# A two-layer hybrid decoder trunk on one core: small columns loaded from SyncE, dilated heads merged inside the attention loop, contiguous operands for two sets of transposes

## The chip, the cores and the metric

The kernel runs on one core of a Trainium2 chip as one launch. The metric is device microseconds of that core for the whole launch, as the median of several executions. Four engines compute: TensorE (PE in the rows, with its weight loads as PEld), VectorE (DVE), ScalarE (ACT) and GpSimd (POOL). SyncE (SP) only issues DMAs; ScalarE issues some too. Each engine works through its own instructions in order, and engines wait for each other on semaphores.

## The reference

256 tokens of width 1024 go through two layers and a final RMSNorm, all in f32. In each layer a conditioning vector `c` gives shift, scale and gate by `silu(c) @ w + b`, once for the token mixer and once for the experts.

```python
for l in range(DEPTH):                                   # DEPTH = 2
    shift, scale, gate = adaln(c, ada_mix_w[l], ada_mix_b[l])
    h = rmsnorm(x, norm_mix_g[l]) * (1.0 + scale) + shift
    x = x + gate * token_mixer(h, ...)
    shift, scale, gate = adaln(c, ada_ffn_w[l], ada_ffn_b[l])
    h = rmsnorm(x, norm_ffn_g[l]) * (1.0 + scale) + shift
    x = x + gate * channel_mixer(h, ...)
return rmsnorm(x, final_g)

# token_mixer: three branches of h, gated per channel
#  a: 12 dilated attention heads in 3 groups of 4 (dilation 1, 4, 16, each over 129 keys);
#     the three groups are merged by a softmax over their log-sum-exps:
wts = softmax(stack(lses), axis=0); ya = sum_over_groups(wts * outs)          # 256 wide
#  b: causal pooling over 2, 4, 8, 16 tokens;  c: latent attention, 8 heads with rotary keys
mix = sigmoid(ga) * (ya @ w_oa) + sigmoid(gb) * (yb @ w_ob) + sigmoid(gc) * (yc @ w_oc)
return mix @ w_out

# channel_mixer: shared expert + top 8 of 64 experts (width 256) per token
y = (silu(xb @ w1[e]) * (xb @ w3[e])) @ w2[e]
```

## The kernel before, in words

**Blocks.** A setup block is followed, per layer, by a mixer block and an experts block, and at the end by a norm. Between blocks all engines meet at a barrier. Inside a block each engine's order is written out by hand.

**Setup** (`hybrid_trunk`, L253 to L401). SyncE loads `c`, the positions, then the 12 MB of `ada_mix_w` of layer 0 as eight slices of 1.5 MB (`ada0_w`, L264; its tile reads `ada_w` in the rows), with `x` behind the second, then the gate bias (L265). ScalarE first issues 18 small DMAs (L323): nine columns of norm gains, adaLN biases and scales per layer, 1 to 4 KB each, into `cols`. Only then does it compute `silu(c)` (L326). VectorE repeats that (L367), computes rotary angles and reciprocals, and adds the eight slices, each weighted by `silu(c)`: L378 the first, L382 the next six, L387 the last in two halves. TensorE forms the gate with the same slices (L277), and sums VectorE's result over partitions (L283). VectorE adds the biases from `cols` (L399 to L401), which waits for all 18 small DMAs, and the block ends.

**Mixer** (`mixer_block`). Projections through a two-slot ring `wring`, filled by SyncE; then the attention loop. A unit is one pair of heads and one block of 128 queries; there are 20, numbered u, of which the first 12 are the dilated heads. In step u TensorE makes the scores of unit u (L1003), in some steps one gate projection of 8 matmuls (L920, `project`), the transposes of the probabilities of unit u-1 (L1015), and the output of unit u-2 (L1028). VectorE scales and masks the scores of unit u and takes the row maxima (L794 to L805), and copies the transposed probabilities of u-1 (L813). In layer 0 it also does one step of the next layer's adaLN sums (L525, `ada_steps`) while u < 16. ScalarE does the exponentials (L663), the gate's tanh (L623), and copies the outputs of u-2 (L674), which frees bank 7.

Behind the loop, TensorE runs the last gate projection. In layer 0 it then sums the next layer's adaLN result (L888) and gate (L895), and in both layers two matmul groups of branch b (L1040). VectorE meanwhile takes the adaLN sums, then merges the dilated heads: the shares of the groups (L827 to L830), their exponentials on ScalarE (L680), the merge of `heads_o` (L837 to L853, once per query block), with the division of the other heads (L841, L848) between. `y_nat` then goes through 12 transposes (L1063), the branches (L1040), the gated mix (L860 to L867), 16 transposes of `mix` (L1079, `turn_mix`), and `w_out` (L1090).

**Experts** (`experts_block`). 68 items per layer, 64 slots wide or 32 slots narrow, one set of expert weights (3 MB) each, except that four sets serve two items. A four-slot ring is refilled by SyncE (L1199 `w1`, `w3`; L1202 `w2`) when TensorE has used a slot. Per item TensorE runs `down` (L1728), a quarter of the gather (L1776), `up` (L1712 wide, L1717 narrow), `turn` (L1756 and two transposes of `g_sb`, L1759) and `scatter` (L1742). `g_sb` is the product on VectorE (L1469, L1471). The transposes read every second column of it:

```python
for j in range(2):
    mm = pe.transpose(y_bank[:, j * w:(j + 1) * w], g_sb[0:w, j::2], ident[0:w, 0:w])
```

Of the kernel before, what the change touches and what calls it, by code (L numbers as in the profile page):

```python
# [108 lines left out]
UNITS = [(pair, qb) for pair in range(HEADS // 2) for qb in range(TB)]  # L109
GATE_GROUPS = [(c, blk) for c in range(6) for blk in range(TB)]  # L110
# [21 lines left out]
def hybrid_trunk(nc, t, out):  # L132
    stack = ExitStack()
    with stack:
# [100 lines left out]
        with ExitStack() as scope, nc.Block() as block:  # L235
# [19 lines left out]
            def _(sp):  # L255
# [3 lines left out]

                w = t["ada_mix_w"][0].rearrange("(p k) n -> p k n", k=KD)  # L260
# [50 lines left out]
            def _(act):  # L311
                for layer in range(DEPTH):
                    loads = []
                    for i, kind in enumerate(("mix", "ffn")):
                        bias = t[f"ada_{kind}_b"][layer]
                        loads += [(8 * i, t[f"norm_{kind}_g"][layer].rearrange("(p k) -> p k", k=KD)),
                                  (16 + 8 * i, bias[0:D].rearrange("(p k) -> p k", k=KD)),
                                  (32 + 8 * i, bias[D:2 * D].rearrange("(p k) -> p k", k=KD))]
                    loads += [(48, t["pool_scale"][layer].rearrange("(g p) -> p g", p=P)),
                              (52, t["cq_norm_g"][layer].rearrange("(j p) -> p j", p=P)),  # L320
                              (52 + JQ, t["ckv_norm_g"][layer].rearrange("(j p) -> p j", p=P))]
                    for at, src in loads:
                        act.dma_start(cols[:, layer, at:at + src.shape[1]], src, allow_slow_non_contiguous=True  # L323
                                      ).then_inc(cols_in, 16)
# [118 lines left out]
def mixer_block(nc, t, layer, g, sb, block):  # L443
# [84 lines left out]
    def w_view(n, rows, width):  # L528
        return wring[:, n % W_SLOTS, 0:rows * width].rearrange("p (r n) -> p r n", r=rows)
# [31 lines left out]
    def _(sp):  # L561

        for n, (src, col, width) in enumerate(W_LOADS):
# [19 lines left out]
            if src in ("w_in", "w_out"):  # L583
                dst = w_view(n, KD, width)
                sp.dma_start(dst, w[:, col:col + width].rearrange("(p k) n -> p k n", k=KD)
# [7 lines left out]
    def _(act):  # L593
# [62 lines left out]
        for u in range(len(UNITS) + 2):  # L656
            if u < len(UNITS):
# [20 lines left out]
        for qb in range(TB):  # L678
            act.wait_ge(S["coef_in"], qb + 1)
            act.activation(fac[:, 2 * qb], fac[:, 2 * qb], ACT.Exp).then_inc(S["coef_out"], 1)  # L680
# [17 lines left out]
    def _(dve):  # L698
# [15 lines left out]
        def take_gate(which):  # L714
# [3 lines left out]
            for half in range(2):  # L718
                gate = gates[which][0][:, 512 * half:512 * (half + 1)]
                ins = dve.tensor_tensor(gate, bank[4 + half][:], gate, ALU.add)  # L720
# [60 lines left out]
        take_gate(0)  # L781

        for u in range(len(UNITS) + 1):
            if u < len(UNITS):
# [33 lines left out]
        if more:  # L818
            take_columns(bank[6], layer + 1, 0, 2)
            take_gate(1)  # L820
        dve.wait_ge(S["o_taken"], len(UNITS))
        for qb in range(TB):

            nm = neg_max[:, qb, 0:HEADS_A].rearrange("p (g h) -> p g h", g=3)
            f = fac[:, 2 * qb].rearrange("p (g h) -> p g h", g=3)
            w = fac[:, 2 * qb + 1].rearrange("p (g h) -> p g h", g=3)
            own.step(dve.tensor_tensor(w[:, 0], nm[:, 0], nm[:, 1], ALU.min))  # L827
            own.step(dve.tensor_tensor(w[:, 0], w[:, 0], nm[:, 2], ALU.min))
            for grp in range(3):
                own.inc(dve.tensor_tensor(f[:, grp], w[:, 0], nm[:, grp], ALU.subtract))  # L830
            own.wait()
            dve.nop().then_inc(S["coef_in"], 1)
        for qb in range(TB):
            f = fac[:, 2 * qb].rearrange("p (g h) -> p g h", g=3)
            w = fac[:, 2 * qb + 1].rearrange("p (g h) -> p g h", g=3)
            dve.wait_ge(S["coef_out"], qb + 1)
            own.step(dve.tensor_tensor(w, f, den[:, qb, 0:HEADS_A].rearrange("p (g h) -> p g h", g=3), ALU.mult))  # L837
            own.step(dve.tensor_tensor(w[:, 0], w[:, 0], w[:, 1], ALU.add))
            own.step(dve.tensor_tensor(w[:, 0], w[:, 0], w[:, 2], ALU.add))
            own.inc(dve.reciprocal(w[:, 1], w[:, 0]))  # L840
            own.step(dve.reciprocal(den[:, qb, HEADS_A:], den[:, qb, HEADS_A:]))  # L841
            for grp in range(3):
                own.inc(dve.tensor_tensor(f[:, grp], f[:, grp], w[:, 1], ALU.mult))
            own.wait()
            own.inc(dve.tensor_tensor(heads_o[:, qb, 0:HEADS_A], heads_o[:, qb, 0:HEADS_A],
                                      fac[:, 2 * qb, :, None].to_broadcast([P, HEADS_A, DH]), ALU.mult))
# [1141 lines left out]
```

## Time and profile before

| | us |
|---|---|
| three runs: median (lowest to highest) | 1837.15 (1831.73 to 1837.54) |
| the profiled execution's own time | 1829.42 |
| its span, first to last instruction | 1827.4 |
| TensorE busy | 1700.4 (93%) |
| VectorE busy | 710.9 (39%) |
| ScalarE busy | 588.3 (32%) |
| 16 DMA engines, mean over the span | 297 GB/s, 543.53 MB |

The mean granted TensorE clock is 0.975 of its full 2.4 GHz. Busy shares are averages over stages with different limits, so the stages have to be read one by one: 77 us of setup, then per layer some 330 us of mixer and some 540 us of experts.

### The profile page before, as it was taken

To read this page: it belongs to the slowest core of one execution; us is meant where nothing else is said; L and a number is where in the kernel's file an instruction comes from. 1 tells how busy PE (TensorE), PEld (TensorE's weight loads), DVE (VectorE), ACT (ScalarE), POOL (GpSimd) and SP (SyncE) were. 2 spreads that over 40 slices of the span, in tenths; PEclk is the share of its full clock that TensorE was granted. 3 is DMA by queue.
4 is the path that set the end of the run, shared out by engine and by line. 5 is a ranking of instruction groups with operands and counts; after the bars stand their busy time and mean duration, and the time that the engine had idled before them with its cause. 6 is when DMAs were issued, how large, how long until landed. Compare 5 with 4: busy or idle time off the path is not lost. (4 is left out here: it accounts for less than half of the span.)

```text
span 1827.4 us, 31404 instructions
## 1 busy us (share of the span) xinstructions
PE 1700.4 (93%) x11300; PEld 980.1 (54%) x11300; DVE 710.9 (39%) x1817; ACT 588.3 (32%) x1367; POOL 98.0 (5%) x199
## 2 busy tenths in 40 slices
PE   0699999898999999999969999999899999999995
PEld 0587555446455555555538765544545555555553
DVE  1564476325233333333335523332523333333333
ACT  0110322012444444444431032211344444444443
POOL 2000000000000000000010000000000000000001
PEclk9799999998999999999979999999899999999998
DMA  8276565218899999999947642232889999999994
GB/s 311 101 283 253 191 241 207 86 66 329 320 420 422 420 384 421 422 420 375 421 188 295 241 161 93 92 136 71 329 311 422 422 421 389 421 422 421 377 421 171
DMA packets 111711, 543.53 MB, mean 297 GB/s; under 512 B 12928, under 2 KB 18048, under 8 KB 60672
## 3 DMA queue, kind: packets, MB, share of 16 engines
q1 hardware_dynamic: 100576, 504.47, 68.8%
q10 hardware_dynamic: 11040, 37.81, 5.7%
q8 instruction: 58, 0.95, 0.2%
q14 instruction: 37, 0.30, 0.0%
HBM read 541.19 MB, written 1.05 MB: 297 GB/s over the span
## 5 line engine op out<-in xcount | busy, mean ns | idle before, releaser
L1712 PE MATMUL bank<-w,xg 128*64 128x512 f32 x1280 | 292.2, 598 | 0.0
L1728 PE MATMUL bank<-w,gT 128*64 128x512 f32 (+1 forms) x1536 | 215.8, 479 | 2.2 <-ACT gT L1386 1.3
L920 PE MATMUL bank<-wring,m_hT 128*128 128x512 f32 x448 | 197.9, 595 | 0.0
L1485 DVE TENSOR_REDUCE w_slot<-spread 128x1 f32<-128x6 f32 x136 | 21.7, 160 | 409.8 <-ACT spread L1384 409.8
L1361 ACT ACTIVATE stage<-bank,mod_b,mod_a 128x256 f32 (+1 forms) x284 | 144.6, 561 | 90.8 <-PE bank L1776 88.4
L1712 PEld LDWEIGHTS bank<-w,xg 128*64 128x64 f32 x1280 | 85.0, 136 | 148.7 <-issue 137.6
L1776 PE MATMUL bank<-onehot,xn_hi 128*128 128x256 f32 x568 | 155.4, 307 | 1.7 <-DVE onehot L1496 1.7
L1384 ACT ACTIVATE spread<-bank 128x262 fp32r<-128x262 f32 x136 | 53.1, 391 | 317.5 <-PE bank L1759 317.5
L1776 PEld LDWEIGHTS bank<-onehot,xn_hi 128*128 128x128 f32 x568 | 106.8, 188 | 86.9 <-issue 84.7
L914 PE MATMUL bank<-m_hT,wring 128*128 128x256 f32 x672 | 149.3, 385 | 0.0
L1776 PE MATMUL bank<-onehot,xn_lo 128*128 128x256 f32 x568 | 140.6, 281 | 0.0
L914 PEld LDWEIGHTS bank<-m_hT,wring 128*128 128x128 f32 x672 | 129.8, 194 | 18.0
L920 PEld LDWEIGHTS bank<-wring,m_hT 128*128 128x128 f32 x448 | 83.3, 190 | 98.5 <-issue 98.1
L525 DVE SCALAR_TENSOR_TENSOR ada_acc<-ada_ring,silu_c,ada_acc 128x1024 f32<-128x1024 f32 (+1 forms) x84 | 114.0, 1407 | 48.8 <-DMA ada_ring<-in_ada_ffn_w 45.1
L1317 POOL COPY xg<-stage 128x256 f32 (+2 forms) x136 | 71.7, 528 | 948.4 <-PE bank L1712 570.1
L1491 DVE SCALAR_TENSOR_TENSOR y_l<-bank,w_slot,y_h 128x512 fp32r<-128x512 f32 (+1 forms) x136 | 87.1, 641 | 90.0 <-ACT y_h L1393 85.5
L1742 PE MATMUL bank<-y_h,spread 64*128 64x256 f32 (+1 forms) x1088 | 115.2, 315 | 2.2 <-DVE y_l L1491 2.2
L1463 DVE TENSOR_TENSOR up_sum<-bank,odd_half 64x512 f32<-64x512 f32 (+1 forms) x136 | 78.0, 573 | 82.2 <-ACT odd_half L1371 82.2
L1717 PE MATMUL bank<-w,xg 128*32 128x256 f32 x1792 | 108.6, 382 | 0.0
L1776 PEld LDWEIGHTS bank<-onehot,xn_lo 128*128 128x128 f32 x568 | 107.5, 189 | 0.1
L1728 PEld LDWEIGHTS bank<-w,gT 128*64 128x64 f32 (+1 forms) x1536 | 62.6, 120 | 78.7 <-issue 50.7
L1393 ACT ACTIVATE y_h<-bank,w_slot 128x512 fp32r<-128x512 f32 (+1 forms) x136 | 81.6, 600 | 64.0 <-PE bank L1728 62.6
(332 smaller groups left out, 1969.5 us busy)
## 6 DMA issues: line engine op xcount, KB each, us to landing
w<-in_exp_w SPq DMA_DIRECT2D x384, 1024.0 KB, 13.0
wring<-in_w_in SPq DMA_DIRECT2D x24, 2048.0 KB, 9.4
ada_ring<-in_ada_ffn_w ACTq DMA_DIRECT2D x32, 768.0 KB, 5.6
ada_w<-in_ada_mix_w SPq DMA_DIRECT2D x8, 1536.0 KB, 20.4
ada_ring<-in_ada_mix_w ACTq DMA_DIRECT2D x16, 768.0 KB, 4.1
wring<-in_w_out SPq DMA_DIRECT2D x4, 2048.0 KB, 8.4
w<-in_sh_w SPq DMA_DIRECT2D x6, 1024.0 KB, 8.8
wring<-in_w_ob SPq DMA_DIRECT2D x4, 1024.0 KB, 6.1
```

The costliest lines, as they stand in the source:

```text
L525: ins = dve.scalar_tensor_tensor(acc, part, silu_c[:, k:k + 1], acc, ALU.mult, ALU.add)
L914: mm = pe.matmul(ps[:, j * T:(j + 1) * T], w[:, k, col + P * j:col + P * (j + 1)], hT[:, k], start=(k == 0), stop=(k == KD - 1))
L920: mm = pe.matmul(ps[:, 0:width], hT[:, k, blk * P:(blk + 1) * P], w[:, k, col:col + width], start=(k == 0), stop=(k == KD - 1))
L1361: ins = act.activation(to[:, k], at[:, j * 256:(j + 1) * 256].rearrange("p (a s) -> p a s", a=1), ACT.Identity, bias=g["mod_b"][:, 1, k:k ...
L1393: act.activation(y_h[:, 0:cols], y_bank[:, 0:cols], ACT.Copy, scale=w_slot[:, i.parity:i.parity + 1]).then_inc(S["y_hi"], 1)
L1463: dve.tensor_tensor(up_sum[:, 0:cols], up_bank[i.parity][0:WIDE, 0:cols], odd_half[:, 0:cols], ALU.add).then_inc(S["added"], 1)
L1491: dve.scalar_tensor_tensor(y_l[:, 0:cols], y_bank[:, 0:cols], w_slot[:, i.parity:i.parity + 1], y_h[:, 0:cols].bitcast(F32), ALU.mult, ALU ...
L1712: mm = pe.matmul(up_bank[i.parity][odd * WIDE:(odd + 1) * WIDE, :], xg[:, i.parity, k], w13[:, i.slot, :, k], start=first, stop=last)
L1717: mm = pe.matmul(up_bank[i.parity][rows, 0:FF], xg[:, i.parity, k, 0:NARROW], w13[:, i.slot, m, k], start=first, stop=last)
L1728: mm = pe.matmul(y_bank[part * w:(part + 1) * w, 0:cols], gT[:, i.parity, j * w:(j + 1) * w], w2[:, i.slot, j, cols * part:cols * (part + ...
L1742: mm = pe.matmul(acc[q][:, blk * 256:(blk + 1) * 256], spread[rows, i.parity, blk, 0:P], y[rows, 256 * n:256 * (n + 1)], start=False, stop ...
L1776: mm = pe.matmul(to[:, 256 * j:256 * (j + 1)], xs[:, blk, k], onehot[:, blk], start=(blk == 0 and xs is xn_hi), stop=(blk == TB - 1 and xs ...
```

## The change

Four edits:

1. The 18 small DMAs move from ScalarE to SyncE: three (layer 0, mixer) ahead of the last 1.5 MB slice, the other 15 behind the gate bias. ScalarE's first work is then `silu(c)`.
2. The merge of the dilated heads moves into the attention loop: the shares ahead of unit 13 (`MERGE_AT` is 14), their exponentials on ScalarE behind unit 14's, the merge of query block 0 ahead of unit 15 and of block 1 ahead of unit 17. Behind the loop only the division of the other eight heads is left.
3. On TensorE, layer 0's adaLN sums for the next layer move behind the two groups of branch b, into other banks (0, 6 and 7); the waits for them move with them.
4. The transposes of `mix` read 128 neighbouring columns instead of every eighth, and `w_out` is loaded with its rows in the matching order. `g_sb` is written by VectorE as two halves (even, odd), read and written with strides there, so that the two transposes of an item read neighbouring columns.

```diff
@@ setup: SyncE (loads), ScalarE no longer issues them @@
+                def load_columns(layer, kinds):
...
+                    for at, src in loads:
+                        sp.dma_start(cols[:, layer, at:at + src.shape[1]], src, allow_slow_non_contiguous=True
+                                     ).then_inc(cols_in, 16)
                 for k in range(KD):
+                    if k == KD - 1:
+                        load_columns(0, [(0, "mix")])
                     if k == 2:
                         sp.dma_start(x[:], ...).then_inc(x_in, 16)
                     sp.dma_start(ada0_w[:, k], w[:, k]).then_inc(ada0_loaded[k], 16)
                 sp.dma_start(gate_mix[0][:], ...).then_inc(gate0_in, 16)
+                load_columns(0, [(1, "ffn")])
+                for layer in range(1, DEPTH):
+                    load_columns(layer, [(0, "mix"), (1, "ffn")])
                 sp.wait_ge(cols_in, 16 * 9 * DEPTH)
@@ attention loop: ScalarE, then VectorE @@
+            if u == MERGE_AT:
+                for n in range(TB):
+                    act.wait_ge(S["coef_in"], n + 1)
+                    act.activation(fac[:, 2 * n], fac[:, 2 * n], ACT.Exp).then_inc(S["coef_out"], 1)
...
+            if u == MERGE_AT - 1:
+                for qb in range(TB):
+                    shares(qb)
+            elif u in (MERGE_AT + 1, MERGE_AT + 3):
+                merge((u - MERGE_AT) // 2)
@@ behind the loop: VectorE @@
-        if more:
-            take_columns(bank[6], layer + 1, 0, 2)
-            take_gate(1)
         dve.wait_ge(S["o_taken"], len(UNITS))
         for qb in range(TB):
...
             own.step(dve.reciprocal(den[:, qb, HEADS_A:], den[:, qb, HEADS_A:]))
...
+            dve.tensor_tensor(yc, heads_o[:, qb, HEADS_A:], den[:, qb, HEADS_A:, None].to_broadcast(
+                [P, HEADS_C, DH]), ALU.mult).then_inc(S["y_ready"], 1)
+        if more:
+            take_columns(bank[0], layer + 1, 0, 2)
+            take_gate(1, 6)
@@ behind the loop: TensorE @@
         project(len(projections) - 1)
+        branch(1, 1)
+        pe.wait_ge(S["proj_taken"], len(projections))
+        branch(0, 1)
         if more:
             pe.wait_ge(S["ada_used"], 8 * KD)
-            pe.wait_ge(S["pt_taken"], len(UNITS))
-            sum_columns(bank[6])
-            sum_gate()
-            pe.wait_ge(S["proj_taken"], len(projections))
-            branch(0, 1)
-            pe.wait_ge(S["ada_bcast"], 2)
-            branch(1, 1)
-        else:
...
+            sum_columns(bank[0])
+            pe.wait_ge(S["o_taken"], len(UNITS))
+            sum_gate(6)
         pe.wait_ge(S["y_ready"], TB)
@@ transposes and what they read @@
-                    mm = pe.transpose(bank[6 + part][:, ...], mix[:, blk, k::KD], ident[:])
+                    mm = pe.transpose(bank[6 + part][:, ...], mix[:, blk, k * P:(k + 1) * P], ident[:])
+                rows = "(p k) n -> p k n" if src == "w_in" else "(k p) n -> p k n"
-                ins = dve.tensor_tensor(g_sb[:], up_sum[:, 0:FF], silu_sb[:], ALU.mult)
+                ins = dve.tensor_tensor(g_mixed, up_sum[:, 0:FF].rearrange("p (m j) -> p m j", j=2),
+                                        silu_sb[:].rearrange("p (m j) -> p m j", j=2), ALU.mult)
-                mm = pe.transpose(y_bank[:, j * w:(j + 1) * w], g_sb[0:w, j::2], ident[0:w, 0:w])
+                mm = pe.transpose(y_bank[:, j * w:(j + 1) * w], g_sb[0:w, j], ident[0:w, 0:w])
```

SyncE's DMAs in the setup block, before (ScalarE's 18 are not on this engine):

```order
L256 DMA c_col<-in_c 128x8
L257 DMA pos_i<-in_positions 128x2x1
L264 DMA ada_w<-in_ada_mix_w 128x3072 x2
L263 DMA x<-in_x 128x2x1024
L264 DMA ada_w<-in_ada_mix_w 128x3072 x6
L265 DMA gate_mix<-in_ada_mix_b 128x1024
```

and now, where `cols` are the small columns:

```order
L258 DMA c_col<-in_c 128x8
L259 DMA pos_i<-in_positions 128x2x1
L283 DMA ada_w<-in_ada_mix_w 128x3072 x2
L282 DMA x<-in_x 128x2x1024
L283 DMA ada_w<-in_ada_mix_w 128x3072 x5
L274 DMA cols<-in_norm_mix_g 128x8
L274 DMA cols<-in_ada_mix_b 128x8 x2
L283 DMA ada_w<-in_ada_mix_w 128x3072
L284 DMA gate_mix<-in_ada_mix_b 128x1024
L274 DMA cols<-in_norm_ffn_g 128x8
L274 DMA cols<-in_ada_ffn_b 128x8 x2
L274 DMA cols<-in_pool_scale 128x4x1
```

Three small loads stand ahead of the eighth slice and fifteen behind the gate bias; the other eleven of those follow directly.

VectorE in layer 0's attention loop, from the copy and the adaLN step of u = 14 into unit 15, before:

```order
L813 COPY att<-bank 128x512
L525 SCALAR_TENSOR_TENSOR ada_acc<-ada_ring,silu_c,ada_acc 128x1024
L525 SCALAR_TENSOR_TENSOR ada_acc<-ada_ring,silu_c,ada_acc 128x8x64
L800 TENSOR_SCALAR att<-bank 128x128
L801 SCALAR_TENSOR_TENSOR att<-bank,mask 128x128
L800 TENSOR_SCALAR att<-bank 128x128
L801 SCALAR_TENSOR_TENSOR att<-bank,mask 128x128
L804 TENSOR_REDUCE neg_max<-att 128x2
```

and now (the first row is again the copy of u = 14; L809 to L821 are the merge of query block 0):

```order
L858 COPY att<-bank 128x512
L534 SCALAR_TENSOR_TENSOR ada_acc<-ada_ring,silu_c,ada_acc 128x1024
L534 SCALAR_TENSOR_TENSOR ada_acc<-ada_ring,silu_c,ada_acc 128x8x64
L809 TENSOR_TENSOR fac<-fac,den 128x12
L810 TENSOR_TENSOR fac<-fac 128x4
L811 TENSOR_TENSOR fac<-fac 128x4
L812 RECIPROCAL fac<-fac 128x4
L814 TENSOR_TENSOR fac<-fac 128x4 x3
L817 TENSOR_TENSOR xn_o<-xn_o,fac 128x768
L820 TENSOR_TENSOR q_y<-xn_o 128x256
L821 TENSOR_TENSOR q_y<-q_y,xn_o 128x256
L845 TENSOR_SCALAR att<-bank 128x128
```

Eight rows stand between the adaLN step and unit 15's first scaling where there were none; the same rows stand ahead of unit 17, and ten small ones (L798 to L801) ahead of unit 13.

TensorE behind layer 0's attention loop, from the last gate projection on, before:

```order
L920 MATMUL bank<-wring,m_hT 128x512 x8
L888 MATMUL bank<-ones,ada_acc 128x1 x16
L895 MATMUL bank<-ada_acc,ones 128x512 x2
L1040 MATMUL bank<-wring,uT 128x512 x8
L1063 MATMUL bank<-ident,q_y 128x128 x12
L1040 MATMUL bank<-wring,qk_t 128x512 x14
```

and now:

```order
L937 MATMUL bank<-wring,m_hT 128x512 x8
L1057 MATMUL bank<-wring,uT 128x512 x8
L905 MATMUL bank<-ones,ada_acc 128x1 x16
L912 MATMUL bank<-ada_acc,ones 128x512 x2
L1075 MATMUL bank<-ident,q_y 128x128 x12
L1057 MATMUL bank<-wring,qk_t 128x512 x14
```

The adaLN sums (128x1 x16) and the gate's (128x512 x2) stand behind the two groups of branch b (`wring,uT`), next to the transposes of `y_nat` (`ident,q_y`).

## Rows read from the trace of the kernel before

**Rows 1.** Windows view: busy us by engine (PE, PEld, DVE, ACT, POOL), PEclk, DMA

```profile
0.00:77.40 77.40, 23.22 (x64) 13.75 (x64) 30.33 (x104) 5.43 (x9) 13.13 (x21) 0.91 0.48 184
222.00:330.00 108.00, 107.23 (x428) 60.85 (x427) 72.10 (x130) 28.00 (x103) 0.00 (x0) 1.00 0.55 197
450.00:860.00 410.00, 408.20 (x3476) 216.52 (x3476) 135.41 (x372) 177.98 (x401) 30.78 (x58) 1.00 0.96 394
```

**Rows 2.** Timeline of the setup block (start, length), ScalarE's DMA issues

```profile
5.75 11.06 ACTq L323 DMA_DIRECT2D cols<-in_norm_mix_g  x1
...
35.49 0.56 ACTq L323 DMA_DIRECT2D cols<-in_cq_norm_g  x1
36.08 2.84 ACTq L323 DMA_DIRECT2D cols<-in_ckv_norm_g  x1
```

**Rows 3.** Timeline of the setup block, the sums on VectorE and TensorE

```profile
49.80 14.64 DVE L382 SCALAR_TENSOR_TENSOR ada_acc<-ada_w,silu_c,ada_acc 128x2048 f32<-128x2048 f32 x6
...
64.54 3.75 DVE L387 SCALAR_TENSOR_TENSOR ada_cols<-ada_w,silu_c,ada_acc 128x1024 f32<-128x1024 f32 x2
...
68.34 6.99 PE L283 MATMUL bank<-ones,ada_cols 128*128 128x1 f32 x32 [10.87 <-DVE ada_cols L387]
```

**Rows 4.** Tile view of ada_w, its last two loads

```profile
L264 SPq DMA_DIRECT2D ada_w<-in_ada_mix_w x2: 449/793/1137, 5.6 to 6.1; - x2
...
DMA to landing us min/median/max: 28.5/30.2/31.8
```

**Rows 5.** Timeline of layer 0's attention loop

```profile
291.69 0.69 DVE L813 COPY att<-bank 128x512 f32<-128x512 f32 x1 [1.10 <-PE bank L1015]
...
301.59 0.57 ACT L623 ACTIVATE tanh_g<-bank 128x512 f32<-128x512 f32 x1
...
302.98 0.38 PE L1015 MATMUL bank<-ident,att 128*128 128x128 f32 x2
...
304.54 7.03 PE L920 MATMUL bank<-wring,m_hT 128*128 128x512 f32 x16
```

**Rows 6.** Timeline behind the attention loop, layer 0, last row layer 1

```profile
330.63 3.63 PE L888 MATMUL bank<-ones,ada_acc 128*128 128x1 f32 x32
...
337.33 0.15 DVE L827 TENSOR_TENSOR fac<-neg_max 128x4 f32<-128x4 f32 x1
...
342.66 0.17 DVE L837 TENSOR_TENSOR fac<-fac,den 128x12 f32<-128x12 f32 x1
...
344.77 0.68 DVE L848 TENSOR_TENSOR q_y<-xn_o,den 128x512 f32<-128x512 f32 x1
...
346.43 2.82 PE L1063 MATMUL bank<-ident,q_y 128*128 128x128 f32 x12 [3.48 <-DVE q_y L853]
...
1216.13 1.53 PE L1063 MATMUL bank<-ident,q_y 128*128 128x128 f32 x12 [1.31 <-DVE q_y L853]
```

**Rows 7.** Line views of three transposes' weight loads, then timeline of two pairs

```profile
L1759 PEld LDWEIGHTS bank<-ident,g_sb x10: 190/202/213, 881.8 to 909.3; 64*128 64x128 f32 x6, 32*128 32x128 f32 x4
...
L1063 PEld LDWEIGHTS bank<-ident,q_y x12: 138/142/143, 1216.1 to 1217.3; 128*128 128x128 f32 x12
...
L1079 PEld LDWEIGHTS bank<-ident,qT_mix x16: 186/188/194, 377.1 to 386.5; 128*128 128x128 f32 x16
...
906.22 0.42 DVE L1469 TENSOR_TENSOR g_sb<-up_sum,silu_sb 64x256 f32<-64x256 f32 x1 [0.48 <-ACT silu_sb L1375]
...
909.16 0.45 PE L1759 MATMUL bank<-ident,g_sb 64*128 64x64 f32 x2
...
1180.14 0.38 PE L1015 MATMUL bank<-ident,att 128*128 128x128 f32 x2
```

**Rows 8.** Tile view of w, one set's loads, then timeline of its use

```profile
L1199 SPq DMA_DIRECT2D w<-in_exp_w x2: 338/358/377, 605.6 to 606.1; - x2
...
DMA to landing us min/median/max: 16.4/17.5/18.7
...
629.09 3.65 PE L1712 MATMUL bank<-w,xg 128*64 128x512 f32 x16
```

More of the change, by code:

```diff
@@ L311, in _ @@
             def _(act):
[L312 to L324, printed above, removed]
                 act.wait_ge(setup_dma, 32)
@@ L712, in take_columns, with take_gate @@
                                      ALU.mult).then_inc(S["mod_ready"], 1)
-        def take_gate(which):
+        def take_gate(which, first):
             dve.wait_ge(S["gate_summed"], which + 1)
@@ L719, in take_gate @@
                 gate = gates[which][0][:, 512 * half:512 * (half + 1)]
-                ins = dve.tensor_tensor(gate, bank[4 + half][:], gate, ALU.add)
+                ins = dve.tensor_tensor(gate, bank[first + half][:], gate, ALU.add)
             ins.then_inc(S["ada_bcast"], 1)
@@ L780, in _, with shares, merge @@
         take_columns(bank[0], layer, 1, 1)
-        take_gate(0)
-        for u in range(len(UNITS) + 1):
+        take_gate(0, 4)
+        def shares(qb):
+            nm = neg_max[:, qb, 0:HEADS_A].rearrange("p (g h) -> p g h", g=3)
+            f = fac[:, 2 * qb].rearrange("p (g h) -> p g h", g=3)
+            w = fac[:, 2 * qb + 1].rearrange("p (g h) -> p g h", g=3)
+            own.step(dve.tensor_tensor(w[:, 0], nm[:, 0], nm[:, 1], ALU.min))
+            own.step(dve.tensor_tensor(w[:, 0], w[:, 0], nm[:, 2], ALU.min))
+            for grp in range(3):
+                own.inc(dve.tensor_tensor(f[:, grp], w[:, 0], nm[:, grp], ALU.subtract))
+            own.wait()
+            dve.nop().then_inc(S["coef_in"], 1)
+        def merge(qb):
+            f = fac[:, 2 * qb].rearrange("p (g h) -> p g h", g=3)
+            w = fac[:, 2 * qb + 1].rearrange("p (g h) -> p g h", g=3)
+            dve.wait_ge(S["coef_out"], qb + 1)
+            own.step(dve.tensor_tensor(w, f, den[:, qb, 0:HEADS_A].rearrange("p (g h) -> p g h", g=3), ALU.mult))
+            own.step(dve.tensor_tensor(w[:, 0], w[:, 0], w[:, 1], ALU.add))
+            own.step(dve.tensor_tensor(w[:, 0], w[:, 0], w[:, 2], ALU.add))
+            own.step(dve.reciprocal(w[:, 1], w[:, 0]))
+            for grp in range(3):
+                own.inc(dve.tensor_tensor(f[:, grp], f[:, grp], w[:, 1], ALU.mult))
+            own.wait()
+            dve.wait_ge(S["o_taken"], 2 * HEADS_A // 2)
+            own.step(dve.tensor_tensor(heads_o[:, qb, 0:HEADS_A], heads_o[:, qb, 0:HEADS_A],
+                                       fac[:, 2 * qb, :, None].to_broadcast([P, HEADS_A, DH]), ALU.mult))
+            ya = y_nat[:, qb, 0:4 * DH].rearrange("p (h e) -> p h e", e=DH)
+            own.step(dve.tensor_tensor(ya, heads_o[:, qb, 0:4], heads_o[:, qb, 4:8], ALU.add))
+            own.inc(dve.tensor_tensor(ya, ya, heads_o[:, qb, 8:12], ALU.add))
+        for u in range(len(UNITS) + 1):
+            if u == MERGE_AT - 1:
[3 more added lines that the diff above has]
+                merge((u - MERGE_AT) // 2)
             if u < len(UNITS):
@@ L833, in _ @@
[L833 to L840, printed above, removed]
-            own.step(dve.reciprocal(den[:, qb, HEADS_A:], den[:, qb, HEADS_A:]))
[L842 to L846, printed above, removed]
-            yc = y_nat[:, qb, 4 * DH:].rearrange("p (h e) -> p h e", e=DH)
-            own.inc(dve.tensor_tensor(yc, heads_o[:, qb, HEADS_A:], den[:, qb, HEADS_A:, None].to_broadcast(
-                [P, HEADS_C, DH]), ALU.mult))
-            own.wait()
-            ya = y_nat[:, qb, 0:4 * DH].rearrange("p (h e) -> p h e", e=DH)
-            own.step(dve.tensor_tensor(ya, heads_o[:, qb, 0:4], heads_o[:, qb, 4:8], ALU.add))
-            dve.tensor_tensor(ya, ya, heads_o[:, qb, 8:12], ALU.add).then_inc(S["y_ready"], 1)
@@ L890, in sum_columns, with sum_gate @@
             mm.then_inc(S["ada_summed"], 1)
-        def sum_gate():
+        def sum_gate(first):
             for half in range(2):
-                mm = pe.matmul(bank[4 + half][:], ones[:, 0:P],
+                mm = pe.matmul(bank[first + half][:], ones[:, 0:P],
                                ada_acc[:, 2 * D + 512 * half:2 * D + 512 * (half + 1)], start=True, stop=True)
@@ L981, in _ @@
         sum_columns(bank[0])
-        sum_gate()
+        sum_gate(4)
         pe.wait_ge(S["qt_taken"], 5)
@@ L1066, in _ @@
         pe.wait_ge(S["yt_taken"], 3)
+        if more:
+            pe.wait_ge(S["mod_ready"], 2)
         for n in range(2 * TB):
@@ L1074, in turn_mix @@
             pe.wait_ge(S["mix_ready"], blk + 1)
+            if more:
+                pe.wait_ge(S["ada_bcast"], 2)
             for part in range(2):
@@ L1078, in turn_mix @@
                 for k in range(4 * part, 4 * part + 4):
-                    mm = pe.transpose(bank[6 + part][:, (k % 4) * P:(k % 4 + 1) * P], mix[:, blk, k::KD], ident[:])
+                    mm = pe.transpose(bank[6 + part][:, (k % 4) * P:(k % 4 + 1) * P], mix[:, blk, k * P:(k + 1) * P], ident[:])
                 mm.then_inc(S["mixt_ready"], 1)
@@ L1127, in experts_block @@
     silu_sb = sb("silu_sb", [WIDE, FF])
-    g_sb = sb("g_sb", [WIDE, FF])
+    g_sb = sb("g_sb", [WIDE, 2, FF // 2])
+    g_mixed = g_sb[:].rearrange("p j m -> p m j")
     y_h = sb("y_h", [P, 512], F32R)
```

34 lines of the change are left out of this document (15 added, 19 removed).

## The prediction

> **What bounds the kernel now.** I read the windows view by stage first, then the timeline of each stage that the change touches.
>
> *Setup.* In the first 77.4 us VectorE is busy 30.33 us, TensorE 23.22, the DMA engines 48% of the time [rows 1]: no resource is full, so a wait sets this stage. The timeline shows which. ScalarE issues its 18 small DMAs, and while SyncE's large slices are in flight an issue of 0.56 us becomes one of 11.06; the last ends at 36.08 + 2.84 = 38.92 [rows 2]. `silu(c)` stands behind them, and VectorE's weighted sums behind `silu(c)`: the six middle ones begin at 49.80, the last ends at 64.54 + 3.75 = 68.29, TensorE's 6.99 us follow [rows 3]. The eighth slice, issued at 6.1, landed 31.8 us later, at 37.9, the seventh, issued at 5.6, 28.5 later, at 34.1 [rows 4]. So all data lay there 30 us before VectorE was done with it.
>
> *Attention loop and what follows it.* TensorE is busy 107.23 of 108 us, VectorE 72.10 [rows 1]: TensorE bounds it. Behind the loop TensorE waits for the merge: 3.48 us in layer 0, 1.31 in layer 1, ahead of the transposes of `y_nat` [rows 6].
>
> *Experts.* TensorE is busy 408.20 of 410 us at full clock, the DMA engines 96% [rows 1]. TensorE bounds it, but the loads are close: the set whose loads were issued at 605.6 and 606.1 landed, with the longer 18.7 us, at 624.8 [rows 8], and TensorE uses it at 629.09 [rows 8]. That is 4.3 us of reserve just ahead of the first sets that serve two items.
>
> **Setup, worked out.** `c` and the positions are the first loads, so `silu(c)` comes within some 5 us and the first sum some 9 later, before 15. Seven sums of at most 14.64 / 6 = 2.44 us then follow landings that come 3.8 us apart (34.1 to 37.9), so only the last waits for its slice. Now it starts at 37.9 + 0.1 and ends at 41.75. Everything behind it is as before, so the block ends 68.29 - 41.75 = **26.5 us earlier**. Three small loads ahead of the eighth slice are 12 KB beside 1.5 MB, nothing I count.
>
> The 15 behind it are needed when TensorE's sums are done, 41.75 + 6.99 = 48.7. SyncE will be blocked in them as ScalarE was until the large slices have drained at 38 to 39. About four are issued by then (the blocked ones come about one per 3.5 us, as the eight between 5.75 and 35.49 did: 29.7 / 8 = 3.7). Eleven remain; at 0.56 us that is 6.2 us, to 45, and with an estimated 2 us for landing 47, inside 48.7. At 2.84 us it is 31 us, to 72, and most of the gain is gone. I take 0.56, since 2.84 was still spent behind large slices, and keep a middle of 1.4 us as a rival (to 54 + 2, or 7 us lost).
>
> The clock is a smaller open point. TensorE's 6.99 us are at 1.2 GHz, after 10.87 us of idling [rows 3]; the same 16 sums take 3.63 at 2.4 GHz [rows 6]. Now the gate's matmuls come right ahead of them, so they may run at the higher level. That gives at most 1.7 us, because the small loads (47) then end last. I count nothing.
>
> **Attention loop, layer 0.** New on VectorE: ten share operations of 0.15 us [rows 6], 1.7 with their waits, ahead of unit 13; per query block a merge. Before, a block took from 342.66 to about 346.4, when its last operation released TensorE, 3.7 us [rows 6]; without the division that stays behind (0.68) it is 3.0. Unit 16 is the tight place. In front of it VectorE has 1.7 + 3.0 = 4.7 us more, and one idle stretch of 1.10 [rows 5] that takes some up: 3.6 late. Its exponentials had ended by 301.6, when ScalarE went on to the gate's tanh, and TensorE came for them at 302.98 [rows 5]: 1.4 of slack, so TensorE waits 2.2. That tanh (0.57) then stands between these exponentials and the copy that frees bank 7, and TensorE wants bank 7 next: 2.8, and with rounding **3 us slower**. Behind that a gate projection of 7.03 us [rows 5] covers the second merge (3.0); without that cover it would cost 3.0 more.
> In layer 1 VectorE has no adaLN steps and waits for the gate projections; each of the additions (at most 3.0) lies beside one of 7.03 us: nothing. The bounds here are 0 and 6 (nothing covered of 2 x 3.0).
>
> **Behind the loop.** `y_nat` is ready before the last gate projection ends, since only two divisions (0.7 each) remain. TensorE does not idle: 3.48 us in layer 0 and 1.31 in layer 1 go [rows 6]. In layer 0 the 12 transposes took 2.82, in layer 1 1.53 [rows 6]; the idling had let the clock fall, so 1.3 more go. Moving the adaLN sums changes only their place; VectorE's three small operations and the gate's additions lie beside the gate's sums and the transposes. **4.7 us gained in layer 0, 1.3 in layer 1.**
>
> **Transposes.** *mix*: the weight loads of contiguous transposes take 142 ns (L1063), of those with a step of 8 floats 188 (L1079) [rows 7]. But the 12 contiguous ones took 1.53 [rows 6], 0.11 us apart, and a longer load that runs beside the matmul before it costs nothing. I count nothing for 32 transposes; the bound is 32 x 0.046 = 1.5. The rearranged `w_out` moves the same bytes in the same 2 KB pieces, nothing.
> *g*: here the load takes 202 ns (L1759) [rows 7], and there are only two in a row, with other work on both sides. A strided pair 64 wide took 0.45 us, a contiguous pair 128 wide 0.38 [rows 7]. At least 0.07 per item; two loads shorter by 60 ns are the upper bound, 0.12; nothing is the lower. Since a pair's length in the trace is partly modelled I take 0.05, near the pair's row: 136 items x 0.05 = **6.8 us gained**, range 0 to 16.
>
> VectorE's product gets strides on all three operands. It takes 0.42 us now and ends at 906.64, and TensorE comes for it at 909.16 [rows 7]: 2.5 us of cover, which I call 2 since items differ. Doubled it would cost nothing; without that cover 136 x 0.42 = 57 us.
> The loads' reserve of 4.3 us shrinks by 24 items x 0.05 = 1.2, at the upper bound by 2.9: no wait yet.
>
> The Trainium skill, page "SBUF — State Buffer", section "Door 1: The DMA port swizzle" (note on cachelines), says that in 16-byte lines a step of up to 4 fp32 values costs nothing. `g_sb` has a step of 2, so by it this edit is worth 0, and the sum is 6.8 us less. The load of 202 ns against 142 speaks against the rule, though not for the whole of 6.8.
>
> **Sum.** -26.5 + 3 - 4.7 - 1.3 - 6.8 = -36.3 us. The profiled execution would go from 1829.4 to 1793.1 (span 1827.4 to 1791.1). The three runs have their median 7.7 us above the profiled one; I carry that over: 1837.15 - 36.3 = **1801**.
>
> **Rivals.**
> - *The small loads end last.* If SyncE needs 1.4 us for each of the eleven, the setup block loses 7 us: 1808. For it: the issues that took 2.84. Against: the next to last took 0.56.
> - *g is worth nothing.* A strided load only has more latency, and it hides under the matmul of `spread`: 1808. For it: L1079, longer loads at the same pace. Against: a pair has no long row to hide in.
> - *g is worth its whole load time, and layer 0's loop hides the merge.* 16 instead of 6.8, and 0 instead of 3: 1789. For it: item after item is bound by TensorE alone.
> - *Slower.* VectorE's strided product comes after `up` has ended, and each item waits. The product must first eat the cover of 2 us [rows 7]. From 0.27 us of wait per item (36.3 / 136) the total turns, so the product would have to take 0.42 + 2 + 0.27, about 2.7 us. At three times that price, 0.8 us of wait, it would end at 1801 + 109 = 1910. Nothing in the trace is that slow per element: L387, strided in and out, takes 3.75 us for 2 x 1024 elements [rows 3], which for 256 is below 0.5 plus the start.
> - *The setup gains only the issues' own length.* The 11.06 us are then a stall that anything ahead of `silu(c)` or behind it would meet, and only 18 issues of half a microsecond leave the path: 9 us instead of 26.5, 1818. Against: `silu(c)` needs no transfer but `c`, the first one.
>
> The Trainium skill, page "DMA: Bandwidth & Descriptors", section "Issuing engines are not separate DMA queues", is the rule behind that last case: starting DMAs on another engine, it says, only saves the sequencer's time, usually small. The row of 11.06 us speaks against it here.
>
> **How the numbers follow.** The sum as worked out 0.50, small loads last 0.13, g nothing 0.17, g full and loop hidden 0.15, setup gains 9 alone 0.02, slower 0.02, no change in total 0.01. The time is the first one's, 1801. The range takes the second, third and fourth in: 1788 to 1812, with some room for the two losses coming together, and leaves about 0.15 out. Three runs spread over 6 us, 0.3%, which is about what a measurement can tell from no change. Faster by over 0.3% (5.5 us) holds in all but the last cases: 0.96; same 0.02; slower 0.02.
>
> **What the profile after would show.** ScalarE's first work is `silu(c)` at about 5 us; the last slice lands near 38 and the setup block is over at about 51. The rows of layer 0's loop show TensorE waiting 2 to 3 us around unit 16 and no other wait; layer 1's loop is as long as before. No idling of TensorE ahead of the transposes of `y_nat`, and 1.5 us for the 12 in both layers. The weight loads of `g_sb` take some 142 ns and an item is 0.05 us shorter; no item waits for a load. Wrong would be: TensorE idle ahead of `up` for a DMA, the last small DMA landing behind 49, or VectorE's product longer than 2 us.

## The result and the profile after

The changed kernel took 1790.29 us (median of four runs, 1787.08 to 1792.10), the kernel before 1834.44 (four runs, 1828.90 to 1837.54). The ratio is 0.976, with an interval of 0.973 to 0.979: 44 us faster, between 38 and 50. The forecast was 1801, range 1788 to 1812. The profiled execution went from 1829.42 to 1790.85, its span from 1827.4 to 1788.8.

Three lines of the page of the kernel after:

```profile
span 1788.8 us, 31407 instructions
PE 1698.0 (95%) x11300; PEld 968.4 (54%) x11300; DVE 732.5 (41%) x1817; ACT 587.2 (33%) x1367; POOL 100.0 (6%) x199
...
PEclk8899999999999999999989999999899999999997
```

TensorE's busy time fell by only 2.4 us (from 1700.4), and its share rose from 93% to 95%; such totals mix idle time with stretches at the lower clock. To see where the time went, I compared TensorE's start of the same work in both timelines:

| TensorE begins | before | after | difference | step |
|---|---|---|---|---|
| first mixer block's transposes | 79.71 | 51.80 | -27.9 | -27.9 |
| scores of unit 0, layer 0 | 212.81 | 187.87 | -24.9 | +3.0 |
| output behind unit 16's transposes | 303.20 | 280.66 | -22.5 | +2.4 |
| transposes of `y_nat` | 346.43 | 322.00 | -24.4 | -1.9 |
| the branches behind them | 349.94 | 324.27 | -25.7 | -1.3 |
| first gather of the experts | 449.92 | 425.04 | -24.9 | +0.8 |
| layer 1's first transposes | 957.47 | 923.57 | -33.9 | -9.0 |
| scores of unit 0, layer 1 | 1090.38 | 1056.69 | -33.7 | +0.2 |
| transposes of `y_nat` | 1216.13 | 1182.98 | -33.2 | +0.5 |
| first gather of the experts | 1318.00 | 1285.58 | -32.4 | +0.7 |
| last scatter but three | 1797.95 | 1758.36 | -39.6 | -7.2 |
| end of the span | 1827.4 | 1788.8 | -38.6 | +1.0 |

*Setup*, timeline of the kernel after, against [rows 2, 3]:

```profile
3.36 0.21 ACT L335 ACTIVATE silu_c<-c_col 128x8 f32<-128x8 f32 x1 [1.29 <-DMA pos_i<-in_positions]
...
19.09 10.12 SPq L274 DMA_DIRECT2D cols<-in_ada_ffn_b  x2
...
37.20 3.79 DVE L396 SCALAR_TENSOR_TENSOR ada_cols<-ada_w,silu_c,ada_acc 128x1024 f32<-128x1024 f32 x2 [1.46 <-DMA ada_w<-in_ada_mix_w]
...
40.21 0.49 SPq L274 DMA_DIRECT2D cols<-in_ckv_norm_g  x1
...
41.05 6.38 PE L305 MATMUL bank<-ones,ada_cols 128*128 128x1 f32 x32 [1.84 <-DVE ada_cols L396]
...
47.53 0.17 DVE L408 TENSOR_TENSOR mod_b<-bank,cols 128x8 f32<-128x8 f32 x1 [3.97 <-PE bank L305]
```

`silu(c)` comes at 3.36 us. The stall is still there, now on SyncE (two issues of 10.12 us together), where nothing waits behind it. VectorE's last sum starts when the last slice lands. The last small load is issued at 40.70, and `cols` is used at 47.53, where TensorE's sums end, without a wait for a DMA.

*Layer 0's attention loop*, timeline after, TensorE around units 14 and 16:

```profile
267.99 0.44 PE L1032 MATMUL bank<-ident,att 128*128 128x128 f32 x2 [0.37 <-ACT att L672]
...
268.93 1.08 PE L1045 MATMUL bank<-vc,att 128*128 128x64 f32 x8 [0.50 <-ACT xn_o L687]
...
279.93 0.44 PE L1032 MATMUL bank<-ident,att 128*128 128x128 f32 x2 [0.81 <-ACT att L672]
...
280.66 1.08 PE L1045 MATMUL bank<-vc,att 128*128 128x64 f32 x8 [0.30 <-ACT xn_o L687]
```

These are the waits that the merge costs: 0.37 + 0.50 at unit 14, where the shares are, and 0.81 + 0.30 at unit 16, first for the exponentials and then for the copy that frees bank 7.

*Behind the loop*, timeline after, against [rows 6]:

```profile
315.03 3.90 PE L905 MATMUL bank<-ones,ada_acc 128*128 128x1 f32 x32
...
318.80 3.37 PE L912 MATMUL bank<-ada_acc,ones 128*128 128x512 f32 x4
...
322.00 1.47 PE L1075 MATMUL bank<-ident,q_y 128*128 128x128 f32 x12
...
1182.98 1.47 PE L1075 MATMUL bank<-ident,q_y 128*128 128x128 f32 x12
```

No idle time stands ahead of the transposes, in either layer, and they take 1.47 us in both.

*Experts*, tile and line views of `g_sb`, kernel after, against [rows 7] (durations in ns, lowest, median, highest):

```profile
L1781 PEld LDWEIGHTS bank<-ident,g_sb x272: 133/136/140, 446.1 to 1767.4; 64*128 64x128 f32 x80, 32*128 32x128 f32 x56
...
L1488 DVE TENSOR_TENSOR g_sb<-up_sum,silu_sb x80: 600/620/633, 443.0 to 1760.8; 64x256 f32<-64x256 f32 x80
```

The load went from 202 to 136 ns, VectorE's product from 418 to 620, with no wait of TensorE behind it. How much that made of an item, the same view shows in layer 1, here before and then after, first and last pair of 68 items:

```profile
L1759 PE MATMUL bank<-ident,g_sb x136: 277/290/329, 1339.0 to 1807.2; 64*128 64x64 f32 x80, 32*128 32x32 f32 x56
```

```profile
L1781 PE MATMUL bank<-ident,g_sb x136: 222/234/272, 1306.6 to 1767.5; 64*128 64x64 f32 x80, 32*128 32x32 f32 x56
```

468.2 us became 460.9 for 67 steps: 0.109 us per item. It can be seen in one item, from its pair of transposes to the product behind them (timelines, before and then after):

```profile
1797.60 0.42 PE L1759 MATMUL bank<-ident,g_sb 32*128 32x32 f32 x2
1797.95 0.51 PE L1742 MATMUL bank<-y_h,spread 64*128 64x256 f32 x4
```

```profile
1758.12 0.31 PE L1781 MATMUL bank<-ident,g_sb 32*128 32x32 f32 x2
1758.36 0.50 PE L1764 MATMUL bank<-y_h,spread 64*128 64x256 f32 x4
```

The work behind the pair begins 0.35 us after it before, and 0.24 now.

### The profile page after: what moved, and what is told of

Read it like the earlier page. It is cut to its first block and busy times, and to the rows that moved or that the text cites. A ratio compares the mean times of both kernels' runs of the same rounds, so it can differ in the third digit from the quotient of the medians.

```text
span 1788.8 us, 31407 instructions
## 1 busy us (share of the span) xinstructions
PE 1698.0 (95%) x11300; PEld 968.4 (54%) x11300; DVE 732.5 (41%) x1817; ACT 587.2 (33%) x1367; POOL 100.0 (6%) x199
```

## The experiments

Each run is compared with runs of the kernel before on its chip (medians 1833.9 to 1834.6). In brackets behind a difference stand the ends of its 95% interval.

### The parts alone

```diff
  e1: the kernel before + the moved small loads (setup) only
  e2: the kernel before + g_sb's two halves only
  e3: the kernel before + the merge in the loop and TensorE's new order only
```

> The kernel before with the first edit alone: the 18 small loads issued by SyncE. Theory: the setup block was held by ScalarE's blocked issues; the changed kernel's trace shows its sums on TensorE 27.3 us earlier and the next block 27.9 us earlier. So this kernel should begin the first mixer block 27.9 us earlier and be 25 to 28 us faster in all, the difference being stretches at half clock (the changed kernel has 111 us of them, the kernel before 94). Its stages are shifted exactly as in the changed kernel until the attention loop: if the fall of the clock at about 182 us belongs to the shift, it is here too (3 us lost by the loop's start). Rival: only the issues' own 9 us leave the path; then 9 us faster.

Measured: 1809.58 us, 25.0 faster (20 to 30). Its trace has TensorE's sums 27.05 us earlier and the first mixer block 27.4 earlier. The 9 us of the rival are excluded. In its trace TensorE's clock did not fall on entering the attention loop, so the shift by itself does not bring the fall.

> The kernel before with g_sb's halves contiguous alone. Theory: the two weight loads of an item (202 ns strided, 136 contiguous in the traces) stand in TensorE's way almost in full; an item is 0.105 us shorter, 136 items 14.3 us. My prediction's term was 6.8. Rival: half of what the experts block gained in the changed kernel came from something else in it, then 7 us. The product on VectorE takes 0.62 instead of 0.42 us and no TensorE wait appears.

Measured: 1820.43 us, 14.2 faster (9 to 18). The load takes 136 ns and the product 619, and 67 items of layer 1 take 460.8 us as in the changed kernel. So it is the whole 14, and it is this edit's. This kernel has no shift of the setup, and yet its trace has a stretch at half clock ahead of layer 0's loop: 136.2 us from the first mixer block's transposes to the scores of unit 0, where the kernel before took 133.1.

> The kernel before with the merge in the attention loop and the sums behind branch b alone. By the changed kernel's trace: layer 0's loop 2.0 us longer (waits around units 14 and 16), 1.9 and 1.2 us shorter behind it; layer 1's loop as long as before and 1.5 us shorter behind it: 2.6 us faster in all. My prediction's terms give 3.0 slower, then 4.7 and 1.3 faster: 3.0 faster. Rival: in layer 1 the loop also grows by 2.0 us (the changed kernel's trace has it; I put it down to a stretch at half clock and not to the merge); if it is the merge, 0 to 1 us faster.

Measured (twelve runs): 1830.80 us, 3.8 faster (0 to 7); the interval reaches down to no gain. In its trace layer 1 takes 124.3 us from the scores of unit 0 to the transposes of `y_nat`, 1.5 less than before, so the merge does not lengthen layer 1's loop. The three parts add up to 43.0 us where the changed kernel gained 44.

### Is it the engine or the place ahead of silu(c)?

```diff
 act.wait_ge(setup_dma, 32)
 act.activation(silu_c[:], c_col[:], ACT.Silu).then_inc(act_setup, 1)
+for layer in range(DEPTH):     # the 18 loads, moved down from the top of ScalarE's code
+    ...
 act.wait_ge(dve_setup, 2)
```

> The kernel before with the 18 small loads left on ScalarE, but issued behind silu(c), ahead of the sine and the squares. If only the place ahead of silu(c) cost the time, VectorE's sums follow the slices as in the changed kernel and ScalarE's blocked issues end at about 39 with the sine and the squares done by 43, ahead of TensorE's sums: 25 to 28 us faster, as the first edit. Rival: the engine matters (ScalarE's queue beside SyncE's slows the slices, or what ScalarE still has to do ends last): 3 us or more less than the first edit alone.

Measured: 1805.00 us, 29.6 faster (23 to 33), no worse than the first edit alone. ScalarE's timeline of this kernel:

```profile
3.35 0.21 ACT L313 ACTIVATE silu_c<-c_col 128x8 f32<-128x8 f32 x1 [1.29 <-DMA pos_i<-in_positions]
...
10.86 17.16 ACTq L325 DMA_DIRECT2D cols<-in_norm_mix_g  x1
...
38.89 0.52 ACTq L325 DMA_DIRECT2D cols<-in_ckv_norm_g  x1
39.46 0.26 ACT L328 ACTIVATE cos_sin<-ang 128x64 f32<-128x64 f32 x1 [35.89 <-issue]
```

One issue takes 17.16 us here and the last ends at 39.4, as late as before the change (38.9). What VectorE and TensorE need for their sums no longer stands behind them. Neither the engine nor the loads were expensive; their place was.

### What a strided weight load costs

```diff
-g_sb = sb("g_sb", [WIDE, 2, FF // 2])
+g_sb = sb("g_sb", [WIDE, FF // 2, 4])      # 8 in the second run; the product fills two of them
-    mm = pe.transpose(..., g_sb[0:w, j], ...)
+    mm = pe.transpose(..., g_sb[0:w, :, j], ...)
```

> The changed kernel, with g_sb spread so that the two transposes read every fourth float (a step of 16 bytes) in place of neighbours; the product writes pairs, two of every four. By the traces a load with a step of 2 took 202 ns, with a step of 1 136, and mix's with a step of 8 188. If any step costs the same, the load takes about 200 ns, an item is again 0.105 us longer, and the kernel takes 1790 + 14 = 1804 us. Rival, the Trainium skill (SBUF page, note on cachelines): in 16-byte lines a step up to 4 floats is free; then the load takes 136 ns and the time is 1790. A third: the price grows with the step, then over 202 ns and more than 14 us.

> As the run before, with a step of 8 floats (32 bytes). If a step of any size costs the same: the load some 200 ns, 1804 us. If the price grows with the step from 4 on: over 202 ns and slower than the run with a step of 4. Step 8 in mix's transposes took 188 ns, which speaks for the first.

Measured: 1802.82 and 1802.16 us, 12 us slower than the changed kernel's 1790.3 and 17 slower than the 1785.8 of its second set of runs, below. The line views of the weight loads, step 4 and then step 8:

```profile
L1781 PEld LDWEIGHTS bank<-ident,g_sb x272: 191/203/218, 443.9 to 1779.0; 64*128 64x128 f32 x80, 32*128 32x128 f32 x56
```

```profile
L1781 PEld LDWEIGHTS bank<-ident,g_sb x272: 180/190/203, 441.7 to 1778.6; 64*128 64x128 f32 x80, 32*128 32x128 f32 x56
```

So 202, 203 and 190 ns for steps of 2, 4 and 8 floats, and 136 for neighbours: the price does not grow with the step. From the first to the last pair of layer 1's items it is 468.7 us with a step of 4 and 467.0 with 8, against 460.9 with neighbours: 0.116 and 0.091 us per item, so the step of 8 is even the cheaper one. The rule of the Trainium skill (page "SBUF — State Buffer", section "Door 1: The DMA port swizzle") by which a step of up to 4 fp32 values is free does not hold for these loads; the measurements decide.

### Why mix gave nothing

```diff
-    mm = pe.transpose(..., mix[:, blk, k * P:(k + 1) * P], ident[:])
+    mm = pe.transpose(..., mix[:, blk, k::KD], ident[:])       # and w_out's rows as before
```

> The changed kernel with mix's transposes and w_out's rows as before (every eighth float). My prediction's term is 0, bound 1.5 us. If two loads of g_sb in a row cost 0.105 us together for 66 ns each, 32 loads of mix that are 46 ns longer could cost 32 x 0.046 = 1.5 us: 1790 to 1792. Either way no verdict in the times; the trace decides, by the spacing of the 16 transposes of a query block: 0.11 us apart if the longer load is hidden, 0.15 or more if not.

Measured: 1787.76 us (1785.91 to 1792.53), no difference. Timelines, one block's eight transposes, of the changed kernel and of this one:

```profile
351.84 1.04 PE L1096 MATMUL bank<-ident,qT_mix 128*128 128x128 f32 x8
351.84 0.80 PEld L1096 LDWEIGHTS bank<-ident,qT_mix 128*128 128x128 f32 x7 [0.29 <-issue]
```

```profile
348.10 1.04 PE L1096 MATMUL bank<-ident,qT_mix 128*128 128x128 f32 x8
348.10 0.85 PEld L1096 LDWEIGHTS bank<-ident,qT_mix 128*128 128x128 f32 x7 [0.24 <-issue]
```

The loads are longer (188 against 141 ns each), the eight matmuls are not. Then the same eight with half the rows, so that each matmul is as short as a wide item's:

```diff
-    mm = pe.transpose(bank[...][:, ... 128 wide], mix[:, blk, ...], ident[:])
+    mm = pe.transpose(bank[...][:, ... 64 wide], mix[0:64, blk, ...], ident[0:64, 0:64])
```

> The changed kernel, with mix's transposes cut to 64 rows each (the form that the wide items' g_sb has); the other 64 tokens of each block are left out. Neighbouring columns. In the traces two loads of g_sb start 60 ns apart when contiguous and 99 when strided; mix's full transposes start 109 ns apart at either step. If a strided load costs only where the matmul beside it is shorter than the load, these sixteen start 60 to 70 ns apart here.

> The same cut, with mix read with a step of 8 floats as before the change; the other 64 tokens of each block are left out. By the theory of the run before these transposes start about 99 ns apart, 30 to 40 ns more than with neighbouring columns. Rival: g_sb gained for another reason (what stands around its pair); then both runs show the same spacing.

Measured, timelines of the run with neighbouring columns and of the one with a step of 8:

```profile
350.38 0.57 PEld L1097 LDWEIGHTS bank<-ident,qT_mix 64*128 64x128 f32 x8 [0.76 <-issue]
350.38 0.71 PE L1097 MATMUL bank<-ident,qT_mix 64*128 64x64 f32 x8
```

```profile
349.04 0.96 PEld L1097 LDWEIGHTS bank<-ident,qT_mix 64*128 64x128 f32 x8 [0.76 <-issue]
349.04 1.09 PE L1097 MATMUL bank<-ident,qT_mix 64*128 64x64 f32 x8
```

Eight short transposes take 0.71 us with neighbouring columns and 1.09 with a step (62 and 111 ns from start to start), where eight full ones take 1.04 with either. A weight load runs beside the matmul ahead of it, and the slower of the two sets the pace. Full matmuls follow each other at 109 ns, about as far apart as the strided loads (111), so there the stride does not show; with short matmuls it does. This shows the mechanism, with the loads themselves at 138 and 202 ns, much as in `g_sb`'s pairs. The Trainium skill has the first half of it (page "TensorE: Matmul & The Clock Gate", section "Step-by-step: what each phase is for": the next tile's weights load while this tile's matmul runs), and here the trace agrees.

### Where the merge should stand

```diff
-MERGE_AT = HEADS_A + 2
+MERGE_AT = HEADS_A + 4
```

> The changed kernel with MERGE_AT 16 in place of 14: shares ahead of unit 15, merges ahead of units 17 and 19, where VectorE has no adaLN steps. In the changed kernel TensorE waits in layer 0 for the exponentials and for ScalarE's copy around unit 14 (0.37 + 0.50) and unit 16 (0.81 + 0.30), 2.0 us. If these waits come from VectorE's additions beside the adaLN steps, those of unit 16's place go, one from the shares at unit 15 may stay at some 0.9, and layer 0 is 1 to 2 us shorter: 1788 to 1789. Rival: the waits move with the merge; then 1790, with waits around units 16 and 18.

```diff
  e9: layer 0 only; layer 1 and TensorE's order as changed
-    shares and merges inside the loop
+    shares(0), shares(1), merge(0), merge(1) behind the loop, then the divisions
```

> The changed kernel, with layer 0's merge behind the loop again (shares, both merges, then the divisions), while TensorE's new order stays (last gate projection, two groups of branch b, then the adaLN sums); layer 1 as changed. Theory: in layer 0 it is the order on TensorE that covers the merge, not its place in the loop. VectorE is idle from 303.5 to 319.0 us in the changed kernel; shares, merges and divisions are some 9.5 us from 301.8 on, so y_nat is ready by some 318 even if ScalarE's exponentials cost 2 us, and TensorE comes at 322.0. The waits around units 14 and 16 (2.0 us) go, nothing comes in their place: layer 0 is 2 us shorter than in the changed kernel, 1788 us. Rival: the merge in the loop is needed; then TensorE idles ahead of the transposes of y_nat again, by up to 3.5 us, and the time is 1790 to 1792.

Measured: 1785.82 (1785.12 to 1786.32) and 1785.59 us (1780.61 to 1790.83). TensorE's timeline at unit 16, of the kernel with the merges ahead of 17 and 19:

```profile
277.85 0.44 PE L1032 MATMUL bank<-ident,att 128*128 128x128 f32 x2 [0.38 <-ACT att L672]
...
278.79 1.08 PE L1045 MATMUL bank<-vc,att 128*128 128x64 f32 x8 [0.50 <-ACT xn_o L687]
```

and of the kernel with layer 0's merge behind the loop, from unit 16 to the transposes of `y_nat`:

```profile
278.86 0.38 PE L1044 MATMUL bank<-ident,att 128*128 128x128 f32 x2
...
308.87 0.69 DVE L879 TENSOR_TENSOR q_y<-xn_o,den 128x512 f32<-128x512 f32 x1
...
316.86 1.96 PE L924 MATMUL bank<-ada_acc,ones 128*128 128x512 f32 x4
...
318.66 1.47 PE L1087 MATMUL bank<-ident,q_y 128*128 128x128 f32 x12
```

With the later merge one pair of waits is left, 0.88 of 1.98 us, where the shares stand beside an adaLN step. With the merge behind the loop none is left, and `y_nat` is ready at 309.6, 9.1 us before TensorE comes. In layer 0 the merge inside the loop is not needed: TensorE's new order alone covers it. Before, the merge could only begin once VectorE had taken the adaLN sums; now these come last. Layer 1, which has no sums to move, kept its merge in the loop in every kernel with the new order; what a merge behind the loop would cost there was not run.

### The changed kernel again

No edit.

> The changed kernel itself once more, unedited. Its trace had stretches at half clock on entering both attention loops (181.7 to 188.5 and 1055.5 to 1062.3 us), which cost some 2 to 3 us each against the kernel before. If these belong to the single execution, some of them are absent or longer in this second trace; if they belong to the program (to its places after the shift), they are there again with the same length. The median should be 1788 to 1792, the median of its first four runs being 1790.3; if it comes at 1786, the versions with a later merge are no faster than it.

Measured: 1785.79 us (six runs, 1783.94 to 1791.41), 48.8 faster (43 to 53). So the two versions above, at 1785.8 and 1785.6, are not shown to be faster than the changed kernel; what their traces save, 1.1 and 2.0 us, is below what the times resolve. The windows view at the entry of the two attention loops, in the first trace of this kernel and in the second (columns as in [rows 1]):

```profile
180.00:190.00 10.00, 9.34 (x42) 6.18 (x41) 2.39 (x8) 2.72 (x5) 0.00 (x0) 0.66 0.62 245
1050.00:1064.00 14.00, 13.35 (x57) 7.98 (x56) 4.29 (x13) 5.91 (x14) 0.00 (x0) 0.76 0.26 99
```

```profile
180.00:190.00 10.00, 9.04 (x39) 5.00 (x39) 5.85 (x15) 2.99 (x9) 0.00 (x0) 1.00 0.49 195
1050.00:1064.00 14.00, 12.87 (x54) 6.89 (x55) 4.74 (x15) 4.38 (x12) 0.00 (x0) 1.00 0.10 36
```

The same program ran there at a mean clock of 0.66 and 0.76 in one execution and at 1.00 in the other. The 3.0 us ahead of layer 0's loop, and the 2.0 us by which layer 1's loop seemed longer, belong to that one execution, not to the change. The second trace is not free of such stretches either: behind layer 0's loop it takes 8.1 us from the start of the adaLN sums to the transposes, the first 7.0.

## Why the prediction was right where it was, and where not

- **Setup, forecast -26.5.** The trace shows -27.3 at TensorE's sums and -27.9 at the next block; alone it is worth 25.0 us (20 to 30). The mechanism is shown: silu at 3.4 us, sums following the slices, last small load issued at 40.7 and in time. Nine were left when the slices had drained, not eleven, at 0.59 us each (5.3 us from 35.43 to 40.70). I had miscounted the blocked issues: between 5.75 and 35.49 there were seven, not eight, 4.2 us each. That the sums might run faster was right in kind: 6.38 us for 6.99, and 4.82 in the trace of the late issue.
- **The rule on issuing engines** (the Trainium skill, page "DMA: Bandwidth & Descriptors", section "Issuing engines are not separate DMA queues"), by which this would give 9 us: another issuing engine saves only its sequencer's time, "usually small relative to the DMA itself". The run with the late issue agrees in that the engine does not matter. But here the sequencer's time was not small: an issue blocked for 10 to 17 us, and what stood behind it on its engine waited.
- **Layer 0's loop, forecast +3.** 1.98 us, in two places. I had put it all on unit 16 and taken nothing for unit 14, where the shares (1.7 us) and their exponentials cost 0.87; unit 16 cost 1.11 instead of 2.8 and rounding. The step that failed is the slack there: since TensorE was itself held up by 0.87 at unit 14, VectorE's lateness against it was smaller by as much; 0.8 us of the difference stay unexplained. Layer 1's loop: no such wait, as forecast.
- **Behind the loop, forecast -4.7 and -1.3.** The idle time went in both layers, and layer 1 gained 1.5. In the first trace layer 0 got 3.2 of 4.7, because the clock fell during the adaLN and gate sums (from their start to the transposes 7.0 us, 5.3 in the trace with the merge behind the loop). I had counted on full clock once the idling was gone. In the ten traces with the new order this stretch takes 5.3 us four times and 6.7 to 8.2 six times, in the four with the old order the sums take 5.3 three times and 7.5 once; whether the order makes the fall more frequent is open. From the end of the last gate projection to the transposes it was 15.8 us before, 13.8 in the first trace and 12.2 in that one.
- **mix, forecast 0.** Right, and for the reason given: the load hides beside the matmul.
- **g, forecast -6.8, range 0 to 16.** This is the term that was mis-sized: 0.05 per item was taken, 0.104 (14.2 us over 136 items) to 0.109 (the views) is what it is. I had 0.12 as the upper bound, from two loads shorter by 60 ns, and shaded it down because of the rows' pair lengths (0.45 against 0.38) and the modelled ends. What stands behind the pair shows it: 0.35 us from the pair's start before, 0.24 after. The starts of the two loads account for a part of that, 99 ns apart before and 60 after; the rest lies between the second load and the work behind it. The matmuls of a pair are too short to hide either load, so 0.11 of the 0.13 us by which the two loads became shorter stands in TensorE's way. The case nearest in time was the one with g in full and a hidden merge (1789), to which I gave 0.15.
- **The product on VectorE.** 0.20 us longer, covered, as forecast. No item waits for expert weights.

The forecast's sum was 36.3; with g at 14.3 and the loop at 2.0 it would have been 44.8, and 44.1 was measured (1834.44 - 1790.29). That agreement is partly luck: in the trace the setup gave 27.9 for 26.5 and the place behind layer 0's loop 3.2 for 4.7, and runs of one kernel differ by up to 17.5 us. The 1801 was also counted from 1837.15, where the four runs gave 1834.44, so 2.7 of the some 11 us between it and 1790.3 lie in the start value, the rest in the sum. In the six later runs the median of the changed kernel was 1785.8, below the range's 1788.

## What to carry to other kernels

An engine that issues small DMAs while large ones are in flight can be blocked for 10 us and more at a time: which engine it is matters less than what stands behind the issues. Strided weight loads matter only where the matmuls beside them are short: compare the starts of successive loads (99 to 111 ns apart with a stride here, 60 without) with the starts of the matmuls beside them, and where these could follow faster, price each load at most of the difference in its length (here 0.055 of 0.066 us). Before squeezing work into a loop's gaps, ask whether a change of order on the engine that waits covers it.

## What was not expected of the hardware

- The price of a stride in a weight load does not grow with it: 202, 203 and 190 ns for steps of 2, 4 and 8 floats, 136 for neighbours.
- VectorE's product takes 620 ns when each output half lies 128 floats from the other, and 419 when the pair lies side by side in a row with a step of 4 (tile view of the step-4 kernel). Its inputs are the same.
- How often TensorE's clock falls to half differs between executions of one program. Runs of the kernel before with a mean granted clock of 0.979 and 0.967 took 1825.3 and 1840.8 us. Why it fell on entering a loop in one execution of the same program and not in another was not settled; no run here separates it.
